# Three heads multiplied in chunks as x lands, and a new order of the front of a decoder layer

### What is the reference?

```python
def layer(x, ...):
    h = rmsnorm(x, norm_mix_g)                 # x * rsqrt(mean(x * x) + EPS) * g
    proj = jnp.einsum('btd,de->bte', h, w_in)  # D_MODEL 2048 -> 3 x 1024
    u_x, u_gate, u_pool = ...
    xc, new_conv = causal_conv(u_x, conv_buf, conv_w, conv_b)   # 4 taps
    hs, h_last = rg_lru(xc, ...)               # h = a * h + b per head, by a scan
    y_lru = hs * jax.nn.gelu(u_gate, approximate=True)
    y_pool, new_pool = pool_mix(u_pool, ...)
    x = x + jnp.einsum('bte,ed->btd', concat(y_lru, y_pool), w_out)
    h2 = rmsnorm(x, norm_mlp_g)
    f = jax.nn.relu(jnp.einsum('btd,df->btf', h2, w_up))        # D_FF 8192
    return x + jnp.einsum('btf,fd->btd', f * f, w_down)
```

### Which lines change?

Three heads (not two) are multiplied in chunks as x lands, from a copy of their weights laid out by chunk; the first unit of x is loaded through ScalarE's queue in two halves. The squares overwrite the unit of x that they come from, and GpSimd folds three of four (before, two). The sums over partitions come ahead of the fourth head. `rstd` starts from an exponential of a logarithm and gets one Newton step, where before it was a square root, a reciprocal and a Newton step. The first tap of the convolution moves from ScalarE to VectorE, and the copy of the last inputs from VectorE to GpSimd. The order of the units of the front, and the places of the heads' work, are new. The core of the diff:

```diff
-STREAM = [("ux", 0), ("ux", 1), ("ux", 2), ("po", 0), ("po", 1), ("po", 2), ("ux", 3), ("po", 3), ("po", 4), ("ux", 4),
-          ("po", 5), ("po", 6), ("ux", 5), ("po", 7), ("ga", 0), ("ux", 6), ("ga", 1), ("ga", 2), ("ux", 7),
-          ("ga", 3), ("ga", 4), ("ga", 5), ("wp", 0), ("ga", 6), ("ga", 7)]
+FRONT = "uuuuppuppuppupupggggggwgg"
+KIND = {"u": "ux", "p": "po", "g": "ga", "w": "wp"}
+STREAM = [(KIND[kind], FRONT[:at].count(kind)) for at, kind in enumerate(FRONT)]
...
-GATE_AT = [(6, 1), (7, 0), (8, 0), (9, 3), (12, 2), (15, 2), (19, 0), (22, 0)]
-UX_BANK = [0, 1, 5, 0, 1, 0, 1, 0]
+GATE_AT = [(5, 0), (6, 1), (7, 0), (9, 0), (11, 0), (14, 0), (17, 0), (19, 0)]
+UX_BANK = [0, 1, 5, 4, 0, 1, 0, 1]
 
 WHOLE = [INDEX["wp", 0]]
 
-W_PARTS = 4
-TOGETHER = 2
+TOGETHER = 3
+FIRST = TOGETHER * BANK
...
-MEANS_AFTER, NORM_AFTER = 3, 4
+X_FREE = max(INDEX["ux", HEADS - 1], PO_END, INDEX["ga", 2])
+
+LOG_AFTER = 4
+MEANS_AFTER = 4
+NORM_AFTER = 4
 UX = [INDEX["ux", m] for m in range(HEADS)]
-EVAC_AFTER = [4, 6, 6, 10, 12, 15, 18, 20]
-GATES_AFTER = [8, 9, 11, 11, 14, 17, 21, 24]
-DECAY_AFTER = [8, 9, 11, 11, 14, 17, 21, 24]
-ROOT_AFTER = [8, 9, 11, 12, 14, 17, 21, 24]
-SCAN_AFTER = [8, 9, 11, 12, 15, 18, 21, 24]
+EVAC_AFTER = [4, 5, 6, 7, 9, 13, 14, 17]
+GATES_AFTER = [6, 7, 8, 10, 12, 15, 18, 21]
+DECAY_AFTER = [6, 7, 8, 9, 12, 15, 18, 21]
+ROOT_AFTER = [6, 8, 9, 10, 13, 15, 19, 21]
+SCAN_AFTER = [6, 7, 9, 10, 13, 15, 19, 21]
...
-            load_part(0, 0)
-            for i in range(X_PER):
-                sp.dma_start(bank_part(raw_slot(LOAD_OF["x", 0]), i), bank_part(d["x_cols"][0], i)).then_inc(first_x_in[i], 16)
-            load_part(1, 0)
-            for c in range(1, W_PARTS):
-                load_part(0, c)
-                load(LOAD_OF["x", c])
-                load_part(1, c)
+            for c in range(X_UNITS):
+                sp.dma_start(first_of(c)[0], d["w_first"][c]).then_inc(first_in[c], 16)
+                if c > 0:
+                    load(LOAD_OF["x", c])
...
             for r in range(BY_POOL):
-                squares = squares_of[r]
+                squares = raw_slot(LOAD_OF["x", r])
                 pool.wait_ge(x_squared, r + 1)
-                pool.tensor_tensor(squares[:, 0:half, :], squares[:, 0:half, :], squares[:, half:X_PER, :],
-                                   ALU.add).then_inc(squares_folded, 1)
-                pool.wait_ge(squares_folded, r + 1)
+                pool.tensor_tensor(squares[:, 0:2 * COLS], squares[:, 0:2 * COLS], squares[:, 2 * COLS:4 * COLS],
+                                   ALU.add).then_inc(pairs_added, 1)
+                pool.wait_ge(pairs_added, r + 1)
                 if r == 0:
-                    pool.tensor_tensor(square_sums[:], squares[:, 0, :], squares[:, 1, :], ALU.add).then_inc(squares_summed, 1)
+                    pool.tensor_tensor(square_sums[:], squares[:, 0:COLS], squares[:, COLS:2 * COLS],
+                                       ALU.add).then_inc(squares_folded, 1)
                 else:
-                    pool.tensor_tensor(squares[:, 0, :], squares[:, 0, :], squares[:, 1, :], ALU.add).then_inc(squares_folded, 1)
-                    pool.wait_ge(squares_folded, r + 2)
-                    pool.wait_ge(squares_summed, r)
-                    pool.tensor_tensor(square_sums[:], square_sums[:], squares[:, 0, :], ALU.add).then_inc(squares_summed, 1)
-
-            pool.wait_ge(*used(UX[HEADS - 1]))
+                    pool.wait_ge(squares_folded, r)
+                    pool.tensor_tensor(square_sums[:], square_sums[:], squares[:, 0:COLS], ALU.add).then_inc(half_summed, 1)
+                    pool.wait_ge(half_summed, r)
+                    pool.tensor_tensor(square_sums[:], square_sums[:], squares[:, COLS:2 * COLS],
+                                       ALU.add).then_inc(squares_folded, 1)
+
+            for m in range(HEADS):
+                pool.wait_ge(ext_ready, m + 1)
+                pool.tensor_copy(lasts[:, m, SAMPLES:SAMPLES + OLD], ext[:, COLS:EXT]).then_inc(last_inputs, 1)
...
+            def first_inputs(r):
+
+                _, wh, wl = (v.rearrange("p (m i e) -> p m i e", m=TOGETHER, i=X_PER) for v in first_of(r))
+                for i in range(X_PER):
+                    k = X_PER * r + i
+                    for m in range(TOGETHER):
+                        if i == 0:
+                            pe.wait_ge(first_hi, first_done(r, m))
+                            pe.wait_ge(first_lo, first_done(r, m))
+                        pe.wait_ge(x_hi_ready, k + 1)
+                        pe.wait_ge(x_lo_ready, k + 1)
+                        for t, (a, x) in enumerate(((wh, x_hi), (wh, x_lo), (wl, x_hi))):
+                            mm = pe.matmul(ps[:, UX_BANK[m], :], a[:, m, i, :], x[:, k, :],
+                                           start=(k == 0 and t == 0), stop=(k == KC - 1 and t == 2))
+                if r > 0:
+                    mm.then_inc(unit_used, 1)
...
             warm_up()
             for r in range(X_UNITS):
-                for w in range(TOGETHER):
-                    lru_input(w, w, slice(X_PER * r, X_PER * (r + 1)))
+                first_inputs(r)
+            spread_norm()
...
-                        if (n, r) == SPREAD_AT:
-                            spread_norm()
...
-            def first_tap(m):
-                act.wait_ge(ext_ready, m + 1)
-                if m >= 3:
-                    act.wait_ge(lru_done, m - 2)
-                act.activation(xc[m % 3][:], ext[:, 0:COLS], ACT.Identity, scale=column("conv_w", m),
-                               bias=column("conv_b", m)).then_inc(tap_ready, 1)
...
+            act.dma_start(vec[:], d["vec"]).then_inc(vec_in, 16)
+            for i in range(2):
+                half = slice(i * UNIT // 2, (i + 1) * UNIT // 2)
+                act.dma_start(raw_slot(LOAD_OF["x", 0])[:, half], d["x_cols"][0][:, half]).then_inc(first_x_in[i], 16)
...
+                act.wait_ge(x_lo_ready, X_PER * (r + 1))
+                act.activation(raw_slot(LOAD_OF["x", r]), raw_slot(LOAD_OF["x", r]), ACT.Square).then_inc(x_squared, 1)
...
+            first_high(0, slice(0, BANK))
+            x_high(0, 0)
+            first_high(0, slice(BANK, 2 * BANK))
+            first_high(0, slice(2 * BANK, 3 * BANK))
+            for i in range(1, X_PER):
+                x_high(0, i)
+            for r in range(1, X_UNITS):
+                first_high(r, slice(0, FIRST))
                 for i in range(X_PER):
-                    k = X_PER * r + i
-                    if r == 0:
-                        act.wait_ge(first_x_in[i], 16)
-                    elif i == 0:
-                        act.wait_ge(*landed(LOAD_OF["x", r]))
-                    act.activation(x_hi[:, k, :], raw_slot(LOAD_OF["x", r])[:, i * COLS:(i + 1) * COLS], ACT.Copy,
-                                   scale=column("g_mix", k)).then_inc(x_hi_ready, 1)
-                high_part(1, r)
-                if r > 0:
-                    square(r - 1)
-            act.wait_ge(squares_summed, BY_POOL)
+                    x_high(r, i)
+                square(r - 1)
...
+            def first_logs():
+                act.wait_ge(spread, 1)
+                act.wait_ge(eps_set, 1)
+                act.activation(all_log, ps[:, 3, :], ACT.Ln, scale=1.0 / D, bias=b["eps"][:]).then_inc(log_ready, 1)
+                act.activation(col_log, ps[0:GROWS, 2, 0:1], ACT.Ln, scale=1.0 / D, bias=b["eps"][0:GROWS, :]).then_inc(log_ready, 1)
+                act.wait_ge(log_ready, 2)
+                act.activation(all_y, all_log, ACT.Exp, scale=-0.5).then_inc(exp_ready, 1)
+                act.activation(col_t, col_log, ACT.Exp, scale=-0.5).then_inc(exp_ready, 1)
...
             def first_means():
 
-                dve.wait_ge(spread, 1)
-                step(dve.tensor_scalar(col_mean, ps[0:GROWS, 3, 0:1], 1.0 / D, EPS, ALU.mult, ALU.add))
-                dve.tensor_scalar(all_mean, ps[:, 4, :], 1.0 / D, EPS, ALU.mult, ALU.add).then_inc(mean_ready, 1)
+                dve.wait_ge(log_ready, 2)
+                step(dve.tensor_scalar(all_mean, ps[:, 3, :], 1.0 / D, EPS, ALU.mult, ALU.add))
+                step(dve.tensor_scalar(col_mean, ps[0:GROWS, 2, 0:1], 1.0 / D, EPS, ALU.mult, ALU.add))
+
+            def newton(y, start, v, t):
+
+                step(dve.scalar_tensor_tensor(out=t, in0=start, scalar=-0.5, in1=start, op0=ALU.mult, op1=ALU.mult))
+                settle()
+                step(dve.tensor_tensor(t, t, v, ALU.mult))
+                settle()
+                return dve.scalar_tensor_tensor(out=y, in0=t, scalar=1.5, in1=start, op0=ALU.add, op1=ALU.mult)
 
             def first_norm():
 
-                dve.wait_ge(mean_ready, 1)
-                dve.wait_ge(root_ready, 1)
-                rsqrt(rstd[:], all_mean, all_t, all_root).then_inc(rstd_ready, 1)
-                rsqrt(rstd_col, col_mean, col_t, col_root).then_inc(col_rstd_ready, 1)
+                dve.wait_ge(exp_ready, 2)
```

(196 more changed lines are left out.)

7 lines of the change are left out of this document (removed).

### What did one profiled run look like?

The page is one execution under the profiler, slowest core; times in us unless marked ns, Lnnn a source line. Parts: engine busy times, 40 slices in busy tenths (PEclk is TensorE's granted clock), DMA queues, the critical chain, the costliest instruction groups (busy, mean ns, idle before and its releaser), DMA issues.

```text
span 637.7 us, 6430 instructions; the slowest of 8 cores (631.1 to 637.7 us)
## 1 busy us (share of the span) xinstructions
PE 586.8 (92%) x2504; PEld 358.7 (56%) x2504; DVE 508.5 (80%) x450; ACT 425.5 (67%) x347; POOL 53.3 (8%) x45
## 2 busy tenths in 40 slices
PE   4789798999989998999999999999999999999991
PEld 4567466777765555556556556545544554545450
DVE  5599898888898889888888879778767777777784
ACT  3662597867598758878678677667666666566662
POOL 1230000000210000004003021014000000000003
PEclk7999898999999999999999999999999999999997
DMA  8999832565599999999999999999999999999951
GB/s 132 280 312 356 320 132 67 198 193 160 187 272 297 338 346 343 347 343 315 343 346 344 347 329 332 342 338 344 344 332 331 344 341 348 339 329 345 346 183 35
DMA packets 29981, 185.23 MB, mean 290 GB/s; under 512 B 3295, under 2 KB 3583, under 8 KB 10104
## 3 DMA queue, kind: packets, MB, share of 16 engines
q1 hardware_dynamic: 29408, 183.23, 86.6%
q0 software_dynamic: 544, 1.60, 0.9%
HBM read 184.04 MB, written 0.78 MB: 290 GB/s over the span
## 4 chain that ended last, share of the span: by engine, by line
PE 44%; DMA 30%; DVE 14%; ACT 7%; issue 2%; SPq 1%; ACTq 0%; DVEq 0%
DMA raw<-w_down 28%; PE ps L477 10%; PE ps L472 9%; PE ps L474 9%; PE ps L521 8%; DVE raw_lo L850 7%; ACT w_hi L663 3%; PE ps L498 3%; PE ps L533 2%; DMA raw<-x_cols 2%; PE ps L504 1%; DVE x_lo L1080 1%; DVE raw_lo L1072 1%; SPq L386 1%; DVE rstd L854 1%
## 5 line engine op out<-in xcount | busy, mean ns | idle before, releaser
L850 DVE TENSOR_TENSOR raw_lo<-raw,w_hi 128x2048 fp32r<-128x2048 f32 x165 | 378.5, 2313 | 86.5 <-ACT w_hi L663 86.3
L663 ACT ACTIVATE w_hi<-raw 128x2048 fp32r<-128x2048 f32 x165 | 313.8, 1917 | 121.0 <-DMA raw<-w_down 72.8
L477 PE MATMUL ps<-raw_lo,f_hi 128*68 128x512 f32 x252 | 71.0, 403 | 6.7 <-DVE raw_lo L850 5.9
L472 PE MATMUL ps<-w_hi,f_hi 128*68 128x512 f32 x252 | 69.5, 397 | 1.9 <-ACT w_hi L663 1.5
L472 PE MATMUL ps<-w_hi,x_hi 128*68 128x512 f32 x256 | 69.8, 394 | 1.1 <-ACT w_hi L663 1.1
L477 PE MATMUL ps<-raw_lo,x_hi 128*68 128x512 f32 x256 | 69.5, 393 | 0.5 <-DVE raw_lo L850 0.4
L474 PE MATMUL ps<-w_hi,x_lo 128*68 128x512 f32 x256 | 69.4, 393 | 0.0
L521 PE MATMUL ps<-x_hi,w_hi 128*128 128x512 f32 x128 | 55.0, 430 | 15.6 <-DVE x_lo L1080 12.5
L474 PE MATMUL ps<-w_hi,f_lo 128*68 128x512 f32 x252 | 68.3, 393 | 0.0
L477 PEld LDWEIGHTS ps<-raw_lo,f_hi 128*68 128x68 f32 x252 | 30.9, 138 | 43.3 <-DVE raw_lo L850 29.1
L521 PE MATMUL ps<-x_hi,raw_lo 128*128 128x512 f32 x128 | 52.2, 408 | 0.0
(11 more groups left out here) (178 smaller groups left out, 505.1 us busy)
## 6 DMA issues: line engine op xcount, KB each, us to landing
raw<-w_up SPq DMA_DIRECT2D x64, 1024.0 KB, 15.0
raw<-w_down SPq DMA_DIRECT2D x63, 1024.0 KB, 25.8
raw<-w_in SPq DMA_DIRECT2D x16, 1024.0 KB, 13.3
raw<-w_out SPq DMA_DIRECT2D x16, 1024.0 KB, 8.4
raw<-w_ux SPq DMA_DIRECT2D x6, 1024.0 KB, 15.0
raw<-x_cols SPq DMA_DIRECT2D x3, 1024.0 KB, 15.0
raw<-w_ux SPq DMA_DIRECT2D x8, 256.0 KB, 13.2
raw<-x_cols SPq DMA_DIRECT2D x4, 256.0 KB, 9.7
```

Source lines behind the costliest of these rows:

```text
L472: pe.matmul(ps[0:rows, bank + c, :], high, wh[:, c * BANK:(c + 1) * BANK], start=first, stop=False)
L477: mm = pe.matmul(ps[0:rows, bank + c, :], high, wl[:, c * BANK:(c + 1) * BANK], start=False, stop=last)
L663: act.activation(split_of(w)[0], raw_of(w), ACT.Copy).then_inc(hi_ready, 1)
L850: dve.tensor_tensor(low, raw_of(w), high.bitcast(F32), ALU.subtract).then_inc(lo_ready, 1)
```

### How long did it take before?

| what | value |
|---|---|
| time, median of 3 runs | 640.77 us (637.26 to 641.95) |
| the profiled execution | 639.93 us; span of the slowest core 637.7 us |
| TensorE (PE) busy | 586.8 us, 92% of the span |
| VectorE (DVE) busy | 508.5 us, 80% |
| ScalarE (ACT) busy | 425.5 us, 67% |
| GpSimd (POOL) busy | 53.3 us, 8% |
| read from HBM | 184.04 MB, 290 GB/s over the span |

### What was predicted before the run?

It took the first 180 us as bound by transfers waiting for slots TensorE frees, VectorE second; 8 us gained at the start, 3 lost at the sums, 4 to 5 gained by the earlier last head: 631.5 us, range 624.5 to 639.

### What happened to the run time?

The edit saved 1.3% of the run time.

The changed kernel takes 0.9874 of the time of the kernel before (95% interval 0.985 to 0.9898): about 632.7 us against 640.8.

A forecast was written before the change was run, and what follows sets the result against it.

The forecast's parts named there:

- The third head in chunks gains 8 us at the start: While x lands, TensorE works off a third head of 10.88 us and is about 8 us ahead at the end of x.
- The earlier last head unit gains 4 to 5 us: In the front, placing the last head unit four units earlier lets the transfers saturate sooner, gaining 4 to 5 us.
- The taps take up what a lost wait leaves, the reciprocal goes as well, so VectorE can follow: VectorE, in the front, takes on 6 us of taps, loses a 6.1 us wait, the reciprocal and one fold, so keeps up.
- TensorE loses 3 us at the norm's sums: Before the fourth head, the norm's sums wait for GpSimd's third fold, some 6 to 8 us, costing TensorE 3.
- the danger that was named: GpSimd's longer folds slow VectorE, TensorE stands at the sums for over 12 us, and the time is about 645 us.
- The end moves by what the front saves: After the front the transfers never stop, so the kernel's end moves by about what the front saves.

### Why was the prediction right in the time and wrong in the reasons?

The prediction was 631.5 us, and the time 0.9874 x 640.8 = 632.7 us. The main cause was not the one it named. **The gain comes from the norm's factor by logarithm and exponential and from the first taps on VectorE.** With these two put back as they were and all else of the change kept, the kernel took 1.0095 of the time before; with them kept, and the third head and the new order undone together, 0.9871, the change's own 0.9874. Put alone on the kernel before, the two gave 0.9861 (0.9762 to 0.996), and a median span of the cores (those at a granted clock of 0.965 or more) of 633.2 us against 640.6 on that chip. That the sum came within 2 us of the time is luck: it gave 12 to 13 us to two parts that together are worth nothing, and nothing to the two that gained.

*The third head in chunks gains 8 us at the start.* The lead was there: three heads and the norm's sums were done at 52.30 us, where it had been 58.94 us. It was not kept to the end. With two heads in chunks and the old order, the sums were done at 52.06 us with half of the third head, 24 products of 0.23 us or 5.5 us, still to come, and yet the output projection began only 1.1 us later than in the changed kernel (181.97 and 180.85 us). At 140 us the lead was still whole: before the output projection the changed kernel had 117 products of heads, pooling and gate left, the other 141. It was lost between 160 and 181 us. There TensorE in the changed kernel stopped for a low half that stood behind a head's work on VectorE, and then for the transfer of `windows`, small matrices that the pooling needs (the timeline: start us, us, engine, line, tiles, and in brackets the idle time before):

```profile
161.99 1.16 PE L516 MATMUL ps<-raw_lo,x_hi 128*80 128x512 f32 x4 [1.26 <-DVE raw_lo L879]
164.15 3.65 PE L587 MATMUL ps<-windows,pool_rows 110*128 110x68 f32 x16 [1.00 <-DMA windows<-windows]
```

and its clock was lower. The stretch from 160 to 176 us, first in the changed kernel, then with two heads and the old order, which had no such stop (us; PE, PEld, DVE, ACT, POOL busy; clock, DMA share, GB/s):

```profile
160.00:176.00 16.00, 13.74 (x71) 10.75 (x70) 13.45 (x15) 11.38 (x14) 2.53 (x5) 0.79 0.68 236
```

```profile
160.00:176.00 16.00, 16.00 (x93) 11.93 (x92) 14.36 (x19) 15.52 (x16) 3.00 (x6) 1.00 0.86 287
```

All eight cores of the changed kernel had the first stop. The five whose granted clock was 0.79 in this stretch began the output projection at 180.4 to 181.4 us, the three that kept 1.00 at 176.4 to 178.2 us. No run took these stops out.

*The earlier last head unit gains 4 to 5 us.* It gained nothing beside the third head. The order alone undone cost 0.5 points (0.992), the third head alone 0.5 points (0.9927), both together nothing (0.9871). Why each alone costs was not tested; the traces show where TensorE stops. With three heads in the old order TensorE came to a pooling unit at 60 us whose low half VectorE had not made, and stopped for 4.36 us; its granted clock was 0.83 from 60 to 80 us. With two heads in the new order it still stopped at 165 to 168 us, for 1.26 us for the low half and 1.60 us for `windows`, at 0.79. With both undone it made neither stop.

*The taps take up what a lost wait leaves, the reciprocal goes as well, so VectorE can follow.* This is the step that failed most: VectorE did follow, with two stops of TensorE for a low half (3.26 us at 92 us, 1.26 at 162), but the sum has no term for the norm and the taps, which undone in the changed kernel cost 1.0095 - 0.9874 = 2.2 points, 14 us, and alone on the kernel before gave some 1.2 to 1.4 points. It counted VectorE's work and VectorE's own wait, and left out what stood still on ScalarE and TensorE. In the kernel before, from 52 to 70 us, VectorE, ScalarE and TensorE went like this:

```profile
56.38 3.34 DVE L854 RECIPROCAL rstd<-squares 128x512 f32<-128x512 f32 x1
...
63.22 0.69 DVE L949 TENSOR_TENSOR ext<-ps,rstd 128x512 f32<-128x512 f32 x1
```

```profile
63.94 0.82 ACT L696 ACTIVATE xc<-ext,vec 128x512 f32<-128x512 f32 x1 [8.92 <-DVE ext L949]
64.67 3.70 ACT L663 ACTIVATE w_hi<-raw 128x2048 fp32r<-128x2048 f32 x2
```

```profile
66.61 0.70 PE L498 MATMUL ps<-w_hi,x_hi 128*80 128x512 f32 x2 [2.23 <-ACT w_hi L663]
...
69.64 1.16 PE L504 MATMUL ps<-raw_lo,x_hi 128*80 128x512 f32 x4 [0.95 <-DVE raw_lo L850]
```

The first bank was emptied 9.75 us after the sums (53.47 to 63.22 us). The kernel gives ScalarE the first tap next; it stood for 8.92 us and then split two weight units one behind the other. TensorE stopped for the high half and then for the low one (2.23 and 0.95 us). Behind these stops its granted clock was 0.54 from 74 to 76 us, near the lower of its two levels (1.2 of 2.4 GHz), and 12 products took 4.57 us, where 24 had taken 5.72. In the changed kernel the same bank is emptied 5.57 us after the sums:

```profile
53.20 1.28 ACT L803 ACT_TABLE_LOAD   x1
54.49 0.63 ACT L803 ACTIVATE norm<-norm 128x512 f32<-128x512 f32 x1
55.03 0.19 ACT L804 ACTIVATE halo_norm<-halo_norm 80x1 f32<-80x1 f32 x1
55.12 1.91 ACT L686 ACTIVATE w_hi<-raw 128x2048 fp32r<-128x2048 f32 x1
```

```profile
56.71 0.69 DVE L956 SCALAR_TENSOR_TENSOR rstd<-norm 128x512 f32<-128x512 f32 x1
...
57.87 0.69 DVE L986 TENSOR_TENSOR ext<-ps,rstd 128x512 f32<-128x512 f32 x1
```

ScalarE goes straight on to a split, and its 37.5 us of standing for the heads' banks, 8 times in the kernel before, are gone; its next stop, 6.28 us, is for TensorE to give a buffer back, while TensorE runs on. On VectorE a tap of its own (0.546 us, put at 0.75) replaces a wait for ScalarE's of some 0.75 us, so that taking work on cost it nothing.

How the gain divides between the two depends on the order. In the changed kernel the norm undone alone costs 0.6 points (0.9933), the taps 1.3 (1.0008). On the kernel before the median span of the cores fell by 7.0 us with the norm alone, by 2.0 with the taps alone and by 7.4 with both. So there the norm is nearly everything, though for the norm alone only one execution counts (637.73 us against 645.28 us at best), and the ratio of the taps alone is 0.9929. Why the order shifts the share stays open.

*TensorE loses 3 us at the norm's sums.* It stood for 0.83 us there. The folds did take long on GpSimd, and beside them VectorE did slow down, the danger that was named: four low halves of x took 8.0 and 6.9 us in place of 2.73. But TensorE had 36 products to make in each chunk, and ran without a recorded stop from 14.48 to 50.24 us, so it hid them.

*The end moves by what the front saves.* Right in kind for this change, too large in size: the output projection began 9.1 us sooner, and the span fell by 6.0 us, the 2.0 MB that had been read more by 200 us. The start of the projection alone does not tell the end: with only the first taps put back on ScalarE it came 4.1 us sooner than in the kernel before, and the time was the same (1.0008).

### What carries over to other kernels?

An operation that waits for another engine, put among the splits, holds up the splits behind it, not only itself: count what stands behind it before calling its move even. When a front is reordered to give one engine a lead, follow the lead up to the place where it should pay, and look for the next thing that this engine must wait for; here 24 products of lead were whole at 140 us and gone at 181. And undo the parts of a change together as well as singly: two parts that each cost half a per cent when undone alone were worth nothing together.

### What was not expected of the hardware?

Beside GpSimd's adds over SBUF VectorE's low halves of x take up to three times as long: 8.07 us for four, against 2.73 us for the four before them with GpSimd idle. The Trainium skill (SBUF — State Buffer, "SBUF: two separate sides") says that VectorE and GpSimd lock a shared pair of ports against each other when VectorE has two inputs in SBUF and GpSimd reads SBUF too; the trace agrees in that these operations read two tiles of SBUF each and slow down only beside the adds, though it shows the slowing and not the lock.

VectorE's reciprocal of 128x512 took 3.34 us, a product of the same size 0.69 us, so the longest part of the old factor was one instruction; logarithm, table load and exponential together took ScalarE 2.8 us (52.34 to 55.12 us). The exponential starts 0.01 us after the load ends. The Trainium skill (ScalarE: Activation LUTs, "What ACT_TABLE_LOAD costs") gives a load of 1283 ns and a drain of about 1380 ns beside it; this trace shows the first, 1.28 us, and around it (53.18 to 54.49 us) no room for the second, so here the switch cost the load alone.
